# Casts two panels ahead in a first attention, and four smaller moves, in a two-block kernel

**Trace summary.** One profiled execution on the slowest core, in us unless ns is written; L12 is line 12 of the kernel. 1 busy time (PEld: TensorE's weight loads), 2 busy tenths in 40 slices (PEclk: granted clock), 3 DMA queues, 4 the chain that ended last, 5 costly groups with the idle time before them and its releaser, 6 DMA issues.

```text
span 3459.5 us, 38825 instructions
## 1 busy us (share of the span) xinstructions
PE 3248.6 (94%) x16388; PEld 2685.2 (78%) x16388; DVE 1778.1 (51%) x2510; ACT 1171.5 (34%) x1523; POOL 165.8 (5%) x228
## 2 busy tenths in 40 slices
PE   3999998999999999999999998989989998999998
PEld 3887886788888888887888887656768876667687
DVE  5455543245555543357633335876543468655434
ACT  3212244543122322237432233233432323335322
POOL 0000011110000000002100000000000010000000
PEclk7999999999999999999999998999989998889898
DMA  4455521114555342231322223221212232212131
GB/s 178 158 195 170 172 84 49 49 62 158 195 177 176 123 157 97 92 111 54 101 98 98 98 74 92 78 67 57 74 50 96 77 113 67 60 50 74 61 98 49
DMA packets 286551, 353.72 MB, mean 102 GB/s; under 512 B 9458, under 2 KB 263210, under 8 KB 286378
## 3 DMA queue, kind: packets, MB, share of 16 engines
q1 hardware_dynamic: 286378, 351.23, 31.4%
HBM read 336.00 MB, written 2.10 MB: 98 GB/s over the span
## 4 chain that ended last, share of the span: by engine, by line
PE 81%; DVE 10%; ACT 5%; issue 1%; DMA 1%; POOL 1%; SPq 0%; DVEq 0%; ACTq 0%; POOLq 0%
PE psum L579 56%; PE psum L700 6%; PE psum L1104 3%; PE psum L658 2%; PE psum L600 2%; PE psum L973 2%; PE psum L1011 2%; DVE w_low L1670 1%; PE psum L776 1%; PE psum L989 1%; DVE psum L1798 1%; PE psum L545 1%; DVE h_low L1810 1%; DVE area L2106 1%; PE psum L654 1%
## 5 line engine op out<-in xcount | busy, mean ns | idle before, releaser
L579 PE MATMUL psum<-h_high,w_high 128*128 128x512 f32 (+1 forms) x2496 | 993.0, 398 | 51.7 <-DVE w_low L1670 22.0
L579 PE MATMUL psum<-h_low,w_high 128*128 128x512 f32 (+1 forms) x2496 | 984.3, 394 | 0.0
L579 PE MATMUL psum<-h_high,w_low 128*128 128x512 f32 (+1 forms) x2496 | 983.0, 394 | 0.0
L1670 DVE TENSOR_TENSOR w_low<-raw,w_high 128x2048 fp32r<-128x2048 f32 (+2 forms) x246 | 546.2, 2228 | 312.0 <-ACT w_high L1172 311.8
L1172 ACT CAST w_high<-raw 128x2048 fp32r<-128x2048 f32 (+3 forms) x254 | 464.2, 1840 | 546.5 <-DMA raw<-in_ffn_w_gu 253.2
L579 PEld LDWEIGHTS psum<-h_high,w_high 128*128 128x128 f32 (+1 forms) x2496 | 475.4, 190 | 163.1 <-issue 35.8
L579 PEld LDWEIGHTS psum<-h_high,w_low 128*128 128x128 f32 (+1 forms) x2496 | 475.2, 190 | 101.7
L579 PEld LDWEIGHTS psum<-h_low,w_high 128*128 128x128 f32 (+1 forms) x2496 | 475.9, 191 | 99.3 <-issue 1.0
L579 PE MATMUL psum<-y_high,w_high 128*128 128x512 f32 x592 | 233.8, 395 | 11.2 <-DVE w_low L1670 8.6
L1914 DVE TENSOR_TENSOR area<-area,psum 128x512 f32<-128x512 f32 x88 | 60.2, 684 | 342.1 <-PE psum L579 333.8
L579 PE MATMUL psum<-y_high,w_low 128*128 128x512 f32 x592 | 231.9, 392 | 0.0
(11 more groups left out here) (279 smaller groups left out, 4419.2 us busy)
## 6 DMA issues: line engine op xcount, KB each, us to landing
raw<-in_ffn_w_gu SPq DMA_DIRECT2D x88, 1024.0 KB, 6.3
raw<-in_mod_w SPq DMA_DIRECT2D x72, 1024.0 KB, 5.1
raw<-in_w_in SPq DMA_DIRECT2D x64, 1024.0 KB, 5.2
raw<-in_ffn_w_down SPq DMA_DIRECT2D x32, 1024.0 KB, 7.5
raw<-in_ffn_w_down SPq DMA_DIRECT2D x16, 768.0 KB, 4.8
raw<-in_sb_w_qkv SPq DMA_DIRECT2D x12, 1024.0 KB, 5.1
area<-area SPq DMA_DIRECT2D x92, 128.0 KB, 2.4
raw<-in_lru_w_in SPq DMA_DIRECT2D x10, 1024.0 KB, 5.3
```

The source lines that it names most:

```text
L579: mm = e.matmul(psum[0:width, base + m, :], wv[a][:, at_k, c0:c0 + width], X[b][:, k, :], start=(at_k == 0 and (a, b) == (0, 0)), stop=(at ...
L1670: e.tensor_tensor(w_low[raw_at[m]][:, :n], raw[raw_at[m]][:, :n], w_high[x % NW][:, :n].bitcast(F32), ALU.subtract).then_inc(*q.up(s_low, ...
```

**Timings so far.**

| | before |
|---|---|
| median of three runs | 3450.16 us |
| the profiled execution's own time | 3461.18 us |
| its span | 3459.5 us |
| TensorE busy | 3248.6 us (94%) |
| VectorE busy | 1778.1 us (51%) |
| ScalarE busy | 1171.5 us (34%) |
| GpSimd busy | 165.8 us (5%) |
| mean DMA rate | 102 GB/s |
| TensorE's share of the chain that ended last | 81% |
| VectorE's, ScalarE's | 10%, 5% |

**Reference program.**

```python
def first_block(...):
    for layer in range(2):
        h, g = sublayer_input(x, ...)           # rmsnorm, scale and shift from c @ mod_w
        x = x + 0.5 * g * swiglu(h, ...)        # f0, f2
        h, g = sublayer_input(x, ...)
        y = stick_breaking_attention(h, ...) if layer == 0 else rglru_block(h, ...)   # sb, lru
        x = x + g * y
        h, g = sublayer_input(x, ...)
        x = x + 0.5 * g * swiglu(h, ...)        # f1, f3
    return rmsnorm(x, final_norm_g)

def stick_breaking_attention(h, w_qkv, w_o):    # 16 heads of 64, in blocks of 128 queries
    log_keep = where(mask, log_sigmoid(-z), 0.0)
    later = cumsum(log_keep, axis=3, reverse=True) - log_keep
    w = where(mask, exp(log_sigmoid(z) + later), 0.0)
    ...

def rglru_block(...):                           # softplus(-lam) is the series of the change
    log_a = -8.0 * r * softplus(-lam)
    a = exp(log_a)
    b = sqrt(-expm1(2.0 * log_a)) * (i * xc)
    ...                                         # linear recurrence, times gelu(gate), @ w_out

def hybrid_layer(x, ...):                       # twice: h0, h1
    proj = rmsnorm_2(x) @ w_in
    ya = moba_attention(...) * silu(a_g)
    yb = dsa_attention(...) * silu(b_g)         # keeps the 128 best keys of each query
    yc = dilated_mixture(...) * silu(c_g)
    merged = gates[0] * (ya @ w_br_a) + gates[1] * (yb @ w_br_b) + gates[2] * (yc @ w_br_c)
    return x + merged @ w_out
```

**Change tried.** In the first attention ScalarE and VectorE cast panels up to two ahead of the one at hand. The products for q and k sum one tile of 128 features after the other, each in a bank of its own, with a signal each, and ScalarE takes the tiles one by one, the q tiles between the two casts of its heads. The series for softplus (`decay`) moves from the second row group of `f0` to the third pair of columns in `f2`. In the recurrence the last panels of the first output projection are cast in other places. In the hybrid layers one portion of six selection rounds moves from before the gate `a_g` to head 4, and the merged tiles are split into halves as they come, the first six before the last branches.

```diff
+        def two_ahead_of(i):
+            return min(i + 2, len(panels) - 1)
...
+            def product_tiles(key, X, x_ready, ks):
+
+                i, w, total = w_views(*key)
+                take(i)
+                base = base_of[key] = only[0]
+                wv = [x[:, :total].rearrange("p (k n) -> p k n", n=PANEL) for x in w]
+                wait_panel(i)
+                for m in range(2):
+                    wait_free(base + m)
+                    for at_k, k in enumerate(ks):
+                        for h in range(2):
+                            for step in x_ready(k, h):
+                                q.wait_ge(*at(*step))
+                        for a, b in COMBOS:
+                            mm = e.matmul(psum[:, base + m, :], wv[a][:, at_k, m * P:(m + 1) * P], X[b][:, k, :],
+                                          start=(at_k == 0 and (a, b) == COMBOS[0]), stop=(at_k == len(ks) - 1 and (a, b) == COMBOS[-1]))
+                    mm.then_inc(*q.up(s_product, "product_tile", *key, m))
                 q.mark("w_done", i)
                 return base
...
                 def beside(part, u):
                     key = (stage, part, u)
-                    b = product_tokens(key, H, hr, PANEL) if part == 2 else product(key, H, hr, range(KD), PANEL)
-                    free_pair(b, ("qkv", part, u))
+                    if part == 2:
+                        free_pair(product_tokens(key, H, hr, PANEL), ("qkv", part, u))
+                        return
+                    b = product_tiles(key, H, hr, range(KD))
+                    for m in range(2):
+                        free[b + m] = [("qkv_tile", part, u, m)]
...
+                    if jj == KD // 2 - 1:
+                        q.mark("h_read", stage)
                     key = (stage, "branches", jj)
...
(ScalarE and VectorE, ffn)
-                    if (stage, row) == ("f0", KD):
-                        decay()
+                        if (stage, c0) == ("f2", 2):
+                            decay()
...
(ScalarE, first attention)
+                def kept_tile(part, u, m):
+                    key = (stage, part, u)
+                    q.wait_ge(*at("product_tile", *key, m))
+                    if u > 1:
+                        q.wait_ge(*at("sb_scores", 2 * u - 3))
+                    e.mul((sb_q, sb_k)[part][u % 2][:, m, :], psum[:, base_of.get(key, 0) + m, :], SCALE if part == 0 else 1.0).then_inc(
+                        *q.up(s_taken, "qkv_tile", part, u, m))
+                    if m:
+                        q.mark("qkv", part, u)
...
                         e.copy(sb_high[x], sb_sp[x]).then_inc(*q.up(s_act, "sb_high", p, x))
+                        if both and x == 0:
+                            kept_tile(0, u, 0)
+                            kept_tile(0, u, 1)
                     for part, u in SB_BESIDE.get(p, ()):
-                        take((stage, part, u))
-                        kept(part, u)
+                        split_to(two_ahead_of(number[stage, part, u]))
+                        if part == 2:
+                            kept(part, u)
+                    if both:
+                        kept_tile(1, u, 0)
+                        kept_tile(1, u, 1)
...
(ScalarE, recurrence)
-                    recur(n0)
-                    if more:
-                        take((stage, "gate", n0 + 2))
-                    else:
-                        for c in range(2, NC):
-                            take((stage, "back", 0, c))
+                    recur(n0, () if more else [(stage, "back", 0, 2)])
+                    take((stage, "gate", n0 + 2) if more else (stage, "back", 0, 3))
...
(ScalarE, hybrid)
-                fence(q, (stage, "merged"))
+                q.wait_ge(*at("h_read", stage))
...
(VectorE, first attention)
                     for part, u in SB_BESIDE.get(p, ()):
-                        take((stage, part, u))
+                        split_to(two_ahead_of(number[stage, part, u]))
...
(VectorE, recurrence)
                         take((stage, "x", n0 + 2))
+                    else:
+                        take((stage, "back", 0, 0))
...
(VectorE, hybrid)
-                some(6)
                 gate_rest("a_g", 128)
                 q.mark("past", (stage, "heads_begin"), "DVE")
-                beside = {0: lambda: some(6), 1: lambda: some(6), 2: lambda: some(6), 3: lambda: some(6), 5: select}
+                beside = {0: lambda: some(6), 1: lambda: some(6), 2: lambda: some(6), 3: lambda: some(6), 4: lambda: some(6), 5: select}
...
+                def merged_low(j):
+                    q.wait_ge(*at("h_read", stage))
+                    q.wait_ge(*at("merged_high", stage, j))
+                    e.tensor_tensor(H[1][:, j, :], L.merged[:, j, :], H[0][:, j, :].bitcast(F32), ALU.subtract).then_inc(*q.up(s_vec, "merged_low", stage, j))
...
+                    if jj == KD // 2 - 1:
+                        for j in range(2 * jj):
+                            merged_low(j)
...
-                for j in range(KD):
-                    q.wait_ge(*at("merged_high", stage, j))
-                    e.tensor_tensor(H[1][:, j, :], L.merged[:, j, :], H[0][:, j, :].bitcast(F32), ALU.subtract).then_inc(*q.up(s_vec, "merged_low", stage, j))
+                for j in range(KD - 2, KD):
+                    merged_low(j)
                 project_back(stage, 0, x_of(stage), AFTER[stage])
```

More of the change, by code:

```diff
@@ L584, in product @@
                 return base
+            def product_tiles(key, X, x_ready, ks):
[14 more added lines that the diff above has]
+                    mm.then_inc(*q.up(s_product, "product_tile", *key, m))
+                q.mark("w_done", i)
+                return base
             def product_tokens(key, X, x_ready, n):
@@ L1318, in stick_breaking @@
                 e.preload_act_table_set("natural_log_exp_and_others")
+                def kept_tile(part, u, m):
[7 more added lines that the diff above has]
+                        q.mark("qkv", part, u)
                 for p in range(PAIRS):
+                    u = (p + 1) // 2
+                    both = len(SB_BESIDE.get(p, ())) == 2
                     for x in range(2):
@@ L1365, in gelu, with recur @@
                     e.activation(lru_gelu[n0 // 2 % 2], taken_product((stage, "gate", n0)), ACT.Gelu_apprx_tanh).then_inc(*q.up(s_taken, "gelu", n0))
-                def recur(n0):
+                def recur(n0, between=()):
                     for m in range(2):
@@ L1380, in recur @@
                             *q.up(s_act, "lru_is", n))
+                    for key in between:
+                        take(key)
                     for m in range(2):
```

**After the run.** The kernel needs nearly the same time, 0.4% less.

| | before | after |
|---|---|---|
| median of ten runs | 3449.86 us | 3438.28 us |
| lowest to highest | 3445.27 to 3460.52 us | 3426.32 to 3443.44 us |
| the profiled execution's own time | 3461.18 us | 3441.31 us |

The ratio after to before is 0.996, with a 95% interval of 0.9946 to 0.9974: the change gains 11.6 us, or 0.4%, where 37 us were forecast. The profiled execution of before lies 11 us above its median and that of after 3 us, so the two traces differ by 20 us and not by 11.6.

What follows compares the result with a forecast made beforehand. The prediction took TensorE, busy 94% of the span, to bound the kernel, leaving only its waits and slow-clock stretches to gain. Terms: 23 + 12 + 2.5 + 2.5 - 3 = 37 us, so 3413 us, range 3397 to 3432.

Steps and rivals of the forecast that it cites:

- The series for softplus: First feed-forward: moving it removes one wait of at most 3.9 us; a smaller one may come in its new place; 2.5 us.
- the move: Hybrid layers: six selection rounds go from before the gate to head 4; taken as a loss of 1.5 us a layer.
- Attention: First attention, three two-pair rounds: the 5.8 us wait for a weight's low half and slow product behind go; about 23 us.
- case for no gain: ScalarE's tile copies hold back its casts, attention gains nothing, moved rounds cost 6 us a layer: 3445 us; within 0.5%, 0.11.
- Merged tiles split early: Second-block output projections: the wait up to 4.5 us and most of the slow first product go; 6 us a layer, 12 in all.
- The last small panels of the recurrence: Recurrence: their change saves about 2.5 us of TensorE's remaining waits on low halves.

**Why the prediction was wrong.**

The forecast was 3413 us, 37 us faster; the kernel became 11.6 us faster. **The main cause is the move of six selection rounds from before a gate to head 4 of the hybrid layers.** With those rounds put back and everything else of the change kept, the kernel took 3415.6 us where the kernel before, run beside it, took 3456.9 us, a ratio of 0.9883 (0.9868 to 0.9898), against 0.996 (0.9946 to 0.9974) for the whole change: the move gives back about 0.8%, or 27 us, of a gain of 40. Moved alone into the kernel before, the rounds cost 0.38% (0.23 to 0.52), or 13 us. Beside the same runs of the kernel before, the change with only the series for softplus put back, so with the rounds moved, took 3437.0 us, 21 us more than with the rounds put back. These figures do not give one price, but each is several times the 3 us forecast.

**The step that failed: the move was priced as a loss of 1.5 us a layer.** Its direction was right and its size was not. The forecast had read both rows that matter, VectorE's idle time of 0.56 us at that head and TensorE's wait of 5.8 us on it, and still took the rounds to cost little more than the wait they left.

- The direct part was put at less than half of what it is. The wait before the first heads fell only from 5.9 to 2.6 us, because it then hung on ScalarE's copy, and the wait at head 5 rose from 5.8 to 11.9 us, because VectorE had no idle time there to take the rounds in. That is 2.8 us a layer; with a slower product behind the wait (13.99 us for 13.42) it is some 3.4, so 7 us in both layers.
- A second part was not in the sum at all. From head 5's product to the branches, the same instructions take about 257 or about 265 us, with the granted clock at 0.94 or 0.95 of full speed in the one form and 0.91 or 0.92 in the other. With the rounds moved, 5 of 6 recorded layers had the long form; with the rounds in their old place, 1 of 6. At 7.7 us each that makes, as an estimate from these few records, 10 us for two layers on the mean, and 15 where both turn from short to long.

In the long form the eight score products of head 11 take 4.63 us, where those of head 10 take 2.35 us in the same trace: a factor of 1.97, the two levels of TensorE's clock, 1.2 and 2.4 GHz. Some 6 of the 8 us are lost there, at a granted clock of 0.61 where the short form has 0.89. The Trainium skill, page "TensorE: Matmul & The Clock Gate", section "Part 1: The HAM clock gate", states these two levels, that the gate follows how busy TensorE has recently been, and that the number of slow products at the start of a kernel varies from run to run with the gate's phase. The traces agree as far as the levels go, and they show a variation too, within one execution: one kernel has 257.8 and 264.8 us in its two layers. No run here varied the phase.

Why the long form comes more often with the rounds moved is not settled. The length of a wait alone doesn't decide it: TensorE waits 3.2 us ahead of head 11 in both forms, and a wait of 5.8 us at head 5 stood ahead of 257.0 and 264.8 us in the kernel before, one of 11.9 us ahead of 257.8 and 264.8 us in the change with the series put back. In all six long layers the clock falls inside the wait ahead of head 11, in all eight short ones 0.4 to 2.0 us after it; what sets that moment, and so why the move brings it into the wait more often, no run varied by itself. When the wait was filled with 40 unread products, the product behind it took 11.2 us in place of 14.0, and the ratio to the kernel before was 0.9926 (0.9908 to 0.9944): 12 us (4 to 20, as an estimate from the two intervals) better than the 0.996 of the whole change, of which the two products make 6, where 21 would have come if both stretches had always turned short. Only its fastest execution, 3407 us, was recorded, and there both were short. So the slow product is the idle time's doing, as far as this one execution shows; for the stretch the records show its long form more often with the move than without, and leave open how much of that the idle time does.

**The other terms.**

- Attention (casts two panels ahead, products tile by tile), forecast 23 us: right. Alone it takes the kernel to 0.9937 of before (0.9924 to 0.9949), or 22 us. In the traces the stage falls from 300.4 to 276.0 us: each two-pair round takes 57.1 us instead of 64.8, as the wait of 5.8 us for a low half and 1.9 us of slow clock behind it go. The forecast's case for no gain had a move that costs 6 us a layer, which is what it cost alone, but joined to an attention that gains nothing.
- Merged tiles split early, forecast 12 us: near. From the last gates of a layer to those products of the output projection that take half the tokens, the first layer falls from 62.05 to 59.05 us, the second from 61.72 to 54.44 us, 10.3 in all. In the first layer a wait that had been hidden came up: the projection's first product goes to a fixed pair of banks, which VectorE empties 2.8 us later.
- The series for softplus, moved to the third feed-forward, forecast 2.5 us: nothing in the traces. The first feed-forward gains 5.9 us and the third loses 5.8; the wait is 3.9 us in either place. The forecast took the new wait to be the smaller one, but VectorE had modulation panels to sum behind the series there. With the series put back the ratio to before was 0.9936 (0.9917 to 0.9954), which overlaps the 0.9946 to 0.9974 of the whole change and by itself decides nothing.
- The last small panels of the recurrence, forecast 2.5 us: 1.0 us, from 189.4 to 188.4 us for that stage.

Without the move the forecast would have been 40 us, and 40 were measured (0.9883 of 3450 us, with an interval of 35 to 46), so the shortfall lies in that one term. That the two agree to the microsecond is luck: by the traces the terms sum to 24.4 + 10.3 + 0.1 + 1.0 = 36 us, inside that interval, and the series and the small panels are together 4 us short of their forecast.

**What to carry to other kernels.**

When work moves on an engine that others wait for, price it by the idle time where it arrives and not by the wait it leaves: here 0.56 us of it had to take 6.7 us of rounds, beside a wait of TensorE that was 5.8 us already. A change whose parts act at different times of the run can be tested part by part, and each part undone; here one move cost between a third and two thirds of what the rest gained. Work moved out of one wait on a shared engine can make the same wait elsewhere, as the series did, 3.9 us for 3.9.

**What the runs showed of the hardware that was not expected.**

A stretch of some 1165 TensorE instructions in the same order takes one of two times, 255.5 to 257.8 or 264.6 to 265.2 us, even from layer to layer of one execution, with the granted clock at 0.94 to 0.95 or 0.91 to 0.92. The wait of 3.2 us behind which the two part is the same in both; in the long one the clock falls inside it, in the short one 0.4 to 2.0 us after it. Part of what differs between executions of one kernel may be of this kind, as the ten runs of the whole change spread over 17 us; only one execution of each kernel was recorded, so that is not shown. A term read from one trace can therefore be off by 8 us a layer, whatever the waits say.

Two product forms cost the same: with all sums of one bank in a row, 96 products take 21.99 us, so 11.0 us for 48, and with the two banks in turn, in a hybrid layer, 48 took 10.92 us.
